# The gate's exponential, logarithm and exponential over two channels at once, spread over the units of the up projection

**Trace summary.** How to read it: one execution, slowest core, us unless ns; L and a number is a source line. 1 busy time by engine, 2 the same in 40 slices (tenths; PEclk the granted TensorE clock), 3 DMA queues, 4 the chain that set the end, 5 groups by cost and what they waited for, 6 DMA issues and landing times.

```text
span 2371.7 us, 39245 instructions; the slowest of 8 cores (2359.6 to 2371.7 us)
## 1 busy us (share of the span) xinstructions
PE 1875.0 (79%) x10676; PEld 853.4 (36%) x10676; DVE 1357.2 (57%) x2885; ACT 1429.3 (60%) x2296; POOL 216.0 (9%) x224
## 2 busy tenths in 40 slices
PE   5998686788876787779878778887877888866795
PEld 2554344344333233333333333333333333323342
DVE  2332565465565445776767455564745555574686
ACT  1222343265665576687875768897677989834462
POOL 1000000000000000111110001111000111100131
PEclk9999787699897688899998899999889999988897
DMA  9898461011113463456354211212321121241342
GB/s 153 204 207 227 113 118 47 16 42 40 40 40 79 134 136 72 101 134 141 77 138 137 99 39 65 81 54 81 125 98 45 46 89 54 81 147 67 109 142 80
DMA packets 60816, 230.82 MB, mean 97 GB/s; under 512 B 7152, under 2 KB 25152, under 8 KB 43584
## 3 DMA queue, kind: packets, MB, share of 16 engines
q0 software_dynamic: 18704, 87.41, 18.6%
q1 hardware_dynamic: 37552, 138.79, 16.8%
q10 hardware_dynamic: 4352, 2.10, 0.3%
HBM read 223.79 MB, written 59.64 MB: 120 GB/s over the span
## 4 chain that ended last, share of the span: by engine, by line
PE 44%; DVE 16%; ACT 15%; issue 14%; DMA 8%; DVEq 1%; ACTq 1%; POOL 0%; SPq 0%; POOLq 0%
PE PS L893 9%; PE PS L504 7%; PE PS L991 5%; ACT ARENA L1176 5%; PE PS L885 4%; PE PS L852 3%; ACT ARENA L1172 3%; PE PS L836 3%; PE PS L856 3%; DMA xur<-ARENA 2%; PE PS L871 2%; DMA ARENA<-w_in 2%; ACT ARENA L1341 1%; DVE ARENA L1708 1%; ACT ARENA L1033 1%
## 5 line engine op out<-in xcount | busy, mean ns | idle before, releaser
L893 PE MATMUL PS<-ARENA 128*128 128x512 bf16 (+1 forms) x2080 | 438.5, 364 | 48.1 <-DVE ARENA L1778 29.4
L1172 ACT ACTIVATE ARENA<-PS 128x1024 f32<-128x1024 f32 (+4 forms) x333 | 299.8, 900 | 173.7 <-PE PS L839 102.2
L1270 ACT ACTIVATE ARENA<-PS 128x1024 bf16<-128x1024 f32 (+3 forms) x320 | 287.6, 899 | 69.2 <-PE PS L856 62.4
L1176 ACT ACTIVATE ARENA<-ARENA 128x1024 bf16<-128x1024 f32 (+4 forms) x333 | 310.8, 933 | 1.3
L504 PE MATMUL PS<-ARENA 128*128 128x512 bf16 (+1 forms) x1096 | 275.8, 408 | 29.0 <-DVE ARENA L1366 11.0
L893 PEld LDWEIGHTS PS<-ARENA 128*128 128x128 bf16 x2080 | 189.3, 102 | 270.3 <-issue 100.0
L1678 DVE TENSOR_TENSOR ARENA<-ARENA 128x1024 bf16<-128x1024 bf16 (+3 forms) x288 | 176.9, 614 | 121.4 <-ACT ARENA L1176 87.3
L836 PE MATMUL PS<-ARENA,KT 64*128 64x512 bf16 (+3 forms) x640 | 160.6, 370 | 63.1 <-ACT ARENA L1270 62.5
L991 PE MATMUL PS<-ARENA 128*128 128x512 bf16 (+1 forms) x748 | 182.0, 395 | 29.3 <-DVE ARENA L1814 29.3
L1331 ACT ACTIVATE ARENA<-PS,CONVP 128x512 f32<-128x512 f32 (+1 forms) x220 | 151.4, 699 | 87.3 <-PE PS L893 70.6
L1953 POOL TENSOR_TENSOR ARENA<-ARENA 128x512 f32<-128x512 f32 (+1 forms) x88 | 143.9, 1636 | 583.5 <-DVE ARENA L1803 583.4
(11 more groups left out here) (192 smaller groups left out, 2242.5 us busy)
## 6 DMA issues: line engine op xcount, KB each, us to landing
ARENA<-w_up SPq DMA_DIRECT2D x30, 1024.0 KB, 5.0
ARENA<-lnp POOLq DMA_DIRECT2D x24, 512.0 KB, 6.2
ARENA<-w_dn SPq DMA_DIRECT2D x12, 1024.0 KB, 4.9
ARENA<-w_up POOLq DMA_DIRECT2D x10, 1024.0 KB, 10.8
w_up<-ARENA SPq DMA_DIRECT2D x10, 1024.0 KB, 5.7
xur<-ARENA SPq DMA_DIRECT2D x8, 1024.0 KB, 18.3
ARENA<-xur SPq DMA_DIRECT2D x8, 1024.0 KB, 5.2
ARENA<-xo POOLq DMA_DIRECT2D x16, 512.0 KB, 7.3
```

The source lines that it names most:

```text
L893: ins = pe.matmul(PS[:, b, 0:n], wslot(*wkey)[:, kc, fc * 128:(fc + 1) * 128], XT[:, kc, c0:c0 + n], start=kc == 0, stop=kc == 7)
L1172: act.activation(out=EXPZ_of(z, rows), in_=z, func=AF.Exp, scale=0.125).then_inc(*mark("expz", *key))
L1176: act.activation(out=sp, in_=EXPZ_of(z, rows), func=AF.Ln, bias=1.0, scale=1.0).then_inc(*mark("sp", *key))
L1270: act.activation(out=ATT[it["x"]][:, :, it["q0"]:512], in_=z_of(it), func=AF.Exp, scale=0.125).then_inc(*read_mark("z", *it["job"]))
```

**Starting point.**

| | us |
|---|---|
| three runs | 2375.65, 2374.53, 2376.99; median 2375.65 |
| profiled execution | 2373.2 |
| its span on the slowest core | 2371.7 |
| spans of the eight cores | 2359.6 to 2371.7 |
| PE, DVE, ACT busy in the span | 1875.0, 1357.2, 1429.3 |
| POOL busy in the span | 216.0 |

**Reference program.**

```python
def conv_ffn(x, conv_past, w_up, conv_w, conv_b, w_down):
    t = x.shape[1]
    u = x @ w_up
    u_pad = jnp.concatenate([conv_past.astype(u.dtype), u], axis=1)
    c = conv_b
    for j in range(CONV_W):
        c = c + conv_w[j] * u_pad[:, j:j + t]
    a, g = jnp.split(c, 2, axis=-1)
    return (jax.nn.silu(a) * g) @ w_down, u_pad[:, -(CONV_W - 1):]
```

**Patch.** The two buffers of a half of CB lie side by side in one tile (CBP), as do those of SA (SAP), at the same addresses as before. `dense_units` takes the chunks in pairs c0, c0 + 1, in the order a(c0), a(c0 + 1), g(c0), g(c0 + 1). The entry `gate` is split: `ag` (POOL, per chunk), `sg` (ACT, per pair, in three parts: exponential, logarithm, exponential, each on both chunks at once) and `gate` (DVE, per chunk, the product). Behind a(c0) come `ag` of c0 - 1 and the last part of the pair before; behind a(c0 + 1) the two products of the pair before; behind g(c0) the first part of this pair; behind g(c0 + 1) `ag` of c0 and the second part. The waits follow: `ea`, `la` and `sig` are marked per pair. The sum of the costs, and with it the place of the attention items among the units, stays as it was.

```diff
--- before.py
+++ after.py
@@ -264,8 +264,10 @@
     PF, PBF = pb([128, D], F32), [pb([128, D], BF16) for _ in range(2)]
     PT, OT = [pb([128, 8, 128], BF16) for _ in range(2)], pb([128, 8, 128], BF16)
     pd = Place(d_p)
-    CB = [[pd([128, 576], F32) for _ in range(2)] for _ in range(2)]
-    SA = [pd([128, 576], F32) for _ in range(2)]
+    CBP = [pd([128, 2, 576], F32) for _ in range(2)]
+    CB = [[CBP[i][:, x, :] for x in range(2)] for i in range(2)]
+    SAP = pd([128, 2, 576], F32)
+    SA = [SAP[:, x, :] for x in range(2)]
     UHT = pd([128, 32], F32)
     assert pb.at <= SB_AT and pd.at <= SB_AT
 
@@ -370,15 +372,25 @@
             if k >= 4:
                 yield 2, ("t2", order[k - 4])
         for k, chs in enumerate((range(0, 12), range(12, 20), range(20, 22))):
-            for ch in chs:
-                for wh in ("a", "g"):
+            for c0 in chs[::2]:
+                for n, (ch, wh) in enumerate(((c0, "a"), (c0 + 1, "a"), (c0, "g"), (c0 + 1, "g"))):
                     if s == 0:
                         yield 3, ("upm", ch, wh)
                     yield 8, ("up", ch, wh)
-                if ch:
-                    yield 0, ("gate", ch - 1)
+                    if n == 0 and c0:
+                        yield 0, ("ag", c0 - 1)
+                        yield 0, ("sg", c0 // 2 - 1, 2)
+                    if n == 1 and c0:
+                        yield 0, ("gate", c0 - 2)
+                        yield 0, ("gate", c0 - 1)
+                    if n == 2:
+                        yield 0, ("sg", c0 // 2, 0)
+                    if n == 3:
+                        yield 0, ("ag", c0)
+                        yield 0, ("sg", c0 // 2, 1)
             if k == 2:
-                yield 0, ("gate", 21)
+                for u in (("ag", 21), ("sg", 10, 2), ("gate", 20), ("gate", 21)):
+                    yield 0, u
             if k < 2:
                 for cbk in range(2):
                     for li in lis:
@@ -1324,23 +1336,26 @@
                 if ch >= 2:
                     act.wait_ge(*after("ag" if wi == 0 else "ht", s, ch - 2))
                     if wi == 0:
-                        act.wait_ge(*after("ea", s, ch - 2))
+                        act.wait_ge(*after("ea", s, ch // 2 - 1))
                 job = ("u" if kind == "up" else "um", s, wh, ch)
                 act.wait_ge(*full(*job))
                 c0, n = (0, 512) if kind == "up" else (512, 64)
                 act.activation(out=cb[:, c0:c0 + n], in_=PS[:, bank(*job), 0:n], func=AF.Identity, scale=CONVP[:, 2, chunk:chunk + 1],
                                bias=CONVP[:, 3, chunk:chunk + 1]).then_inc(*mark("cb", *job))
-            elif kind == "gate":
-                ch, n = li, 576 if s == 0 else 512
-                act.wait_ge(*after("conv", s, "a", ch))
-                if ch >= 2:
-                    act.wait_ge(*after("ht", s, ch - 2))
-                e = SA[ch % 2][:, 0:n]
-                act.activation(out=e, in_=CB[0][ch % 2][:, 0:n], func=AF.Exp, scale=-1.0).then_inc(*mark("ea", s, ch))
-                act.wait_ge(*after("ea", s, ch))
-                act.activation(out=e, in_=e, func=AF.Ln, bias=1.0, scale=1.0).then_inc(*mark("la", s, ch))
-                act.wait_ge(*after("la", s, ch))
-                act.activation(out=e, in_=e, func=AF.Exp, scale=-1.0).then_inc(*mark("sig", s, ch))
+            elif kind == "sg":
+                p, part, n = a + (576 if s == 0 else 512,)
+                e = SAP[:, :, 0:n]
+                if part == 0:
+                    act.wait_ge(*after("conv", s, "a", 2 * p + 1))
+                    if p:
+                        act.wait_ge(*after("ht", s, 2 * p - 1))
+                    act.activation(out=e, in_=CBP[0][:, :, 0:n], func=AF.Exp, scale=-1.0).then_inc(*mark("ea", s, p))
+                elif part == 1:
+                    act.wait_ge(*after("ea", s, p))
+                    act.activation(out=e, in_=e, func=AF.Ln, bias=1.0, scale=1.0).then_inc(*mark("la", s, p))
+                else:
+                    act.wait_ge(*after("la", s, p))
+                    act.activation(out=e, in_=e, func=AF.Exp, scale=-1.0).then_inc(*mark("sig", s, p))
 
         run = {"init": init, "p1": project_first, "m1": mixed_first, "memp": memp, "p2": project_second, "m2": mixed_second,
                "f2": fence_two, "r2": retention_step, "mret": mret, "own": own_sample, "smp": sample, "hal": halo_sb, "sb": sb,
@@ -1809,7 +1824,7 @@
                 if ch >= HR:
                     k = (ch - HR) // 8
                     dve.wait_ge(*full("dn", s, k, 1, 4 if s == 0 else 3))
-                dve.wait_ge(*after("sig", s, ch))
+                dve.wait_ge(*after("sig", s, ch // 2))
                 dve.wait_ge(*after("ag", s, ch))
                 dve.tensor_tensor(out=HT[:, ch % HR, 0:n], in0=e, in1=CB[1][ch % 2][:, 0:n], op=ALU.mult).then_inc(*mark("ht", s, ch))
             elif kind == "dn":
@@ -1945,7 +1960,7 @@
             elif kind == "ln2b" and li == order[-1]:
                 pool.wait_ge(*after("normed", s, 2, li))
                 load_norm(s, 4)
-            elif kind == "gate":
+            elif kind == "ag":
                 ch, n = li, 576 if s == 0 else 512
                 a_, g_ = CB[0][ch % 2][:, 0:n], CB[1][ch % 2][:, 0:n]
                 pool.wait_ge(*after("conv", s, "a", ch))
```

**After the run.** The kernel needs nearly the same time, 0.22% less.

The changed kernel took 2371.05 us (median of 14 runs; the kernel before, beside it, 2376.31): ratio 0.9978, 95% interval 0.9968 to 0.9987. The forecast was 2373.6 us, 2 us off the kernel before; measured are 5.3 us off, just beyond the 0.2% taken as the bound of "same". In some executions the cores of one half of the chip show a lower granted clock and take some per cent longer, whatever the kernel; the ratios leave these executions out, and of the profile of before_g4, taken in one of them, only the four cores of the other half are used. The profiled execution took 2369.9 us.

What follows compares the result with a forecast made beforehand. ACT was taken to set the pace in slots 1 and 2, ACT, PE and DVE together in slot 0, DVE in slot 3. Terms -2, -1, -4, -1.5 and +6.5 gave -2 us: 2373.6 us, range 2358 to 2391.

Steps and rivals of the forecast that it cites:

- The triple's saving: Gate activations on ACT: three of 1024 columns replace six of 512, 1.14 us less per pair, 25 us in slots 1 and 2.
- The two-row view: Rival: an activation on both channels' rows costs like two instructions, so only the waits remain; 2410 us, chance 0.03.
- The wait for the product in slots 1 and 2: ACT's evacuation of each pair's first g waits for DVE's product: 1.15 us in 10 of 11 pairs, 23 us.
- Slot 0: Up projection of slot 0: 12 us saved on ACT, 16 us of new wait, 5 us credited; -1 us.
- the credit of 5: Slot 0: shorter ACT parts hold up DVE's evacuation less, so a third of PE's 14.0 us bank wait goes, 5 us.
- The weight loads: Loads issued when a block's last unit is done gain 4 to 8 us of cover; costed at nothing.
- The slots' ends: After the last unit of slots 0 to 2, products start earlier, about 1.3 us in slot 1; -1.5 us in all.
- Collisions of POOL and DVE: POOL's ag and DVE's products no longer delay each other; a third of some 11 us on the path, -4 us.
- Slot 3: Where DVE sets the pace, two new DVE idle times of 0.51 and 0.65 us per pair; +6.5 us (3 to 10).
- The waits don't bite: Rival, faster: DVE is early enough that ACT never stands for the product; -36 us, 2339 us, chance 0.10.
- The wait is longer: Rival, slower: product wait 1.6 us per pair in slots 1 and 2, 2.4 in slot 0; 2390 us, chance 0.25.
- Shorter standstills keep PE's clock up: Rival, faster: 1 us steps on ACT leave PE shorter standstills and a higher clock; -10 us more, 2363 us, chance 0.12.

Runs made afterwards that it cites:

- before_g4: The kernel before the change, with four buffers instead of two for g in slots 1 to 3; ratio 0.9989 of the kernel before.
- g4: The changed kernel with four buffers instead of two for g in slots 1 to 3; ratio 0.9875 of the kernel before.
- new_only_in_3: The kernel before the change, with the new order in slot 3 alone; ratio 1.0040 of the kernel before.
- burst: The changed kernel with the three grouped ACT parts run one after another behind g of the pair's second channel; ratio 1.0102 of the kernel before.
- g4_burst: The changed kernel with four buffers for g in slots 1 to 3 and the three grouped ACT parts in one burst; ratio 1.0028 of the kernel before.
- unbatched: The changed kernel's order and waits, but each of the three ACT parts as two activations of one channel; ratio 0.9995 of the kernel before.

**Why the prediction was right, and where it was not.**

- **The triple's saving** (1.14 us a pair): measured 1.14 by starts. As a length, ACT's work fell by 11.9 us in slot 0 (forecast 12) and by 21.2 in slots 1 and 2 (forecast 25). Where the other 4 are was not traced. The two-row view costs one instruction; that rival is out.
- **The wait for the product in slots 1 and 2**: 21.2 us for 23. g4 and its control show that it, and not something beside it, held the saving back. But ACT's whole idle time rose only by 9.9 and 5.4 us (26.2 to 36.1, 20.2 to 25.6): part of the new wait took the place of old ones. Luck has a part in the sum here: the saving came out 4 us smaller than forecast and the new idle time 8 us smaller, and the two misses offset each other. Over slots 0 to 2 the wait is 43.3 us, above the 20 to 40 that the forecast named as its check.
- **Slot 0**: 22.1 us of wait for 16; ACT's idle time rose by 9.3, and the slot gained 2.0 for 1 (medians). That PE would stand less for the bank that DVE frees late, the credit of 5, did not show: 14.0 us became 12.8 in the same window, forecast a third less.
- **The weight loads** stood at nothing in the sum, with more cover by the new order. The cover came, and it was not nothing: before, PE waits in slot 0 for the up projection's weights, here on core 0 (984 to 1087 us),

```profile
PE PS L893 <- DMA ARENA<-w_up: 2.9, 1, 2.9
```

  and 0 to 4.1 us on the eight cores, longest on the three with the longest slot 0 and the longest span (2.9, 3.6 and 4.1 us; 275.5 to 276.2 us). With the new order in slot 0 this wait is on no core of any profile. With the old one slot 0 lengthens by 1.5 us for each microsecond of it (20 cores of before, new_only_in_3 and before_g4, correlation 0.86). So the slowest cores gained 5 us in slot 0, the median 2. That the wait is the cause is likely and not shown: no run changed the loads alone, and the lower clock goes with it (33 to 41 us of it in slot 0 on those three cores, 24 to 34 on the others).
- **The slots' ends** (-1.5): from the last evacuation to the last product 7.8 us became 6.5 in slot 1, 6.5 became 6.4 in slot 0 and 5.6 became 5.3 in slot 2: -1.7, and in the slot that was named.
- **Collisions of POOL and DVE** (-4): they went, the products are busy 14 us less. What of it was on the path no run tells.
- **Slots 0 to 2 together**: -7.6 for -8.5 forecast. **Slot 3**: +6.7 for +6.5, DVE idle 0.43 and 0.70 for 0.51 and 0.65 a pair.
- **The step that missed** is "-2 + (-1) - 4 - 1.5 + 6.5 = -2 us" taken as the change of the whole time. By the medians the slots give -0.9; the span moved by -4.5, and the largest missing term is -4.3 us between slots 1 and 2, where the same instructions ran at a higher clock. The sum had no term for stretches that the change doesn't touch, nor did the range's reasons, and the weight loads it put at nothing. Whether the change brings the shorter stretch stays open. For it: the medians are 182.8 and 182.6 us in before and new_only_in_3, with every core at 182 or 183, and 176 to 181 in nine of the ten profiles with the new order in slot 1 (183.0 in burst). Against: before_g4 has the old order there, and its four cores show 178.5, 178.7, 182.6 and 182.6.
- **The rivals.** "The waits don't bite" is wrong for the change, and right in slots 1 and 2 once there are four buffers. "The wait is longer" holds in slot 0 alone (2.2 us a pair for its 2.4), and did not decide. "Shorter standstills keep PE's clock up" got 0.12. Its 10 us did not come in the slots, though 4.3 us went with the clock in a stretch that it did not name; and the spreading of the parts, which the forecast priced as overlap and a credit in slot 0, also keeps PE from the lower clock (burst, g4_burst). The change's shorter standstills in slot 2 (time at the lower clock 16 to 7 us) are part of this; that they shortened slot 2 itself is not shown: unbatched has 15 us there, and no more idle time on ACT.

**What to carry to other kernels.**

Price an instruction from start to start, apart for those that depend on the one just ahead and those that don't: here the gain of "fewer, larger activations" was three quarters the spreading of dependent steps. Where steps of two work items are interleaved, ask for each buffer which unit lies between its last reader and its next writer; a wait that an order of work makes moves with the order, and ended only with two more buffers. In a stretch bound by another engine the same order costs and gives nothing, so choose it by stretch.

**What the runs showed that I had not expected.**

- A dependent activation on ACT starts 0.20 to 0.23 us later than an independent one, at 512 columns (0.75 and 0.52) as at 1024 (1.15 and 0.95).
- A stretch of 180 us with identical work is 176 to 184 us long, by 0.37 us for each microsecond that the clock is at its lower level; cores of one kernel differ in it by 7 us. A change of 0.2% is the size of this.
- A median over cores can hide what sets the time. In before one slot takes 270 us on one core and 276 on another with the same program, and the slowest cores are the ones at 276.
- A burst of three activations on ACT in place of three single steps costs 0.55 to 0.9 us a pair of channels in idle time of ACT (6 and 10 us over 11 pairs each in g4_burst), as PE comes late behind it, beside 0.5 us of its own longer work.
